# Hybrid retention, RG-LRU and PEER layer on 8 cores: the recurrent projections go ahead of the retention projections in each unit of the main half

**Profile.** How to read it: one execution, slowest core, us unless ns; L and a number is a source line. 1 busy time by engine, 2 the same in 40 slices (tenths; PEclk the granted TensorE clock), 3 DMA queues, 4 the chain that set the end, 5 groups by cost and what they waited for, 6 DMA issues and landing times.

```text
span 3193.5 us, 44272 instructions; the slowest of 8 cores (3168.5 to 3193.5 us)
## 1 busy us (share of the span) xinstructions
PE 2934.4 (92%) x15480; PEld 1425.3 (45%) x15480; DVE 1472.5 (46%) x2703; ACT 948.0 (30%) x1615; POOL 161.6 (5%) x257
## 2 busy tenths in 40 slices
PE   4787999998989899999989898998999999999998
PEld 2343455544445444444444444443444444444443
DVE  3576455655454210577667766730122333233224
ACT  4677455555034332233333333331100000000002
POOL 0000000000000000000000000000000000000000
PEclk9899999999999999999999999999999999999999
DMA  8565657567764834547856786689566668766743
GB/s 192 93 104 89 101 85 106 79 98 122 134 112 66 154 97 80 109 90 143 155 98 140 142 153 104 138 157 178 164 141 166 152 139 202 171 154 163 184 80 132
DMA packets 305397, 412.42 MB, mean 129 GB/s; under 512 B 156448, under 2 KB 231200, under 8 KB 289312
## 3 DMA queue, kind: packets, MB, share of 16 engines
q0 software_dynamic: 121952, 223.36, 44.7%
q1 hardware_dynamic: 47424, 144.28, 13.4%
q10 hardware_dynamic: 135808, 41.95, 7.0%
HBM read 553.21 MB, written 79.69 MB: 198 GB/s over the span
## 4 chain that ended last, share of the span: by engine, by line
PE 69%; DVE 12%; ACT 7%; issue 6%; DMA 5%; DVEq 0%; ACTq 0%; SPq 0%; POOL 0%; POOLq 0%
PE ps L580 38%; PE ps L795 28%; DVE hot L1390 2%; DMA w<-w_ret 2%; DMA wmq<-w_xqT 2%; PE ps L761 1%; DVE hot L1395 1%; DMA ut<-peer_u 1%; PE ps L589 1%; DVE xc L1173 1%; DVE scr L1316 1%; ACT xna L834 1%; DVE vals L1314 1%; DVE vals L1324 1%; ACT r L920 1%
## 5 line engine op out<-in xcount | busy, mean ns | idle before, releaser
L580 PE MATMUL ps<-xnT,ut 128*128 128x512 bf16 x4096 | 939.3, 385 | 10.9 <-DMA ut<-peer_u 10.9
L795 PE MATMUL ps<-vt,wch 128*128 128x512 bf16 x4096 | 884.2, 379 | 0.0
L795 PEld LDWEIGHTS ps<-vt,wch 128*128 128x128 bf16 x4096 | 400.8, 98 | 483.3
L580 PEld LDWEIGHTS ps<-xnT,ut 128*128 128x128 bf16 x4096 | 397.6, 99 | 461.8 <-issue 39.5
L580 PE MATMUL ps<-xnT,w 128*128 128x512 bf16 x2048 | 452.0, 380 | 11.8 <-DMA w<-w_ret 7.8
L1449 DVE TENSOR_TENSOR hacc<-ps,hacc 128x512 f32<-128x512 f32 x224 | 154.5, 691 | 494.3 <-PE ps L795 490.5
L580 PEld LDWEIGHTS ps<-xnT,w 128*128 128x128 bf16 x2048 | 197.7, 98 | 251.6 <-issue 23.1
L993 ACT ACTIVATE hs<-ps 128x512 bf16<-128x512 f32 x224 | 134.0, 598 | 555.3 <-PE ps L580 555.2
L1050 ACT ACTIVATE junkv<-hacc 128x2048 bf16<-128x2048 f32 x8 | 15.3, 1910 | 867.0 <-DVE hacc L1449 867.0
L1390 DVE TENSOR_TENSOR hot<-iota,slotK 128x1024 bf16<-128x1024 bf16 x256 | 176.9, 691 | 171.6 <-PE ps L761 97.0
L580 PE MATMUL ps<-xnP,w 128*128 128x512 bf16 x768 | 186.0, 400 | 22.2 <-DMA w<-w_lru 12.2
(11 more groups left out here) (199 smaller groups left out, 2407.6 us busy)
## 6 DMA issues: line engine op xcount, KB each, us to landing
ut<-peer_u POOLq DMA_DIRECT2D x128, 512.0 KB, 7.5
vt<-peer_v POOLq DMA_DIRECT2D x32, 2048.0 KB, 15.7
gate_d<-gst ACTq DMA_DIRECT2D x8, 4096.0 KB, 43.2
act_d<-hs SPq DMA_DIRECT2D x112, 256.0 KB, 6.9
grow<-gate_d SPq DMA_DIRECT2D x28, 1024.0 KB, 15.1
wch<-act_d SPq DMA_DIRECT2D x7, 4096.0 KB, 27.9
w<-w_ret POOLq DMA_DIRECT2D x24, 1024.0 KB, 12.7
xs<-xw SPq DMA_DIRECT2D x16, 1024.0 KB, 10.8
```

Source lines behind the costliest of these rows:

```text
L580: mm = pe.matmul(dst, lhsT=lhsT, rhs=rhs, start=i == 0, stop=i == last)
L795: mm = pe.matmul(psum[B.bank(key)][:, :], lhsT=wch[c % 2][:, b, n * 128:(n + 1) * 128], rhs=vt[dc % 2][:, b, :], start=b == 0, stop=b == 15)
```

**Starting point.**

| what | value |
|---|---|
| time, median of 3 runs | 3200.71 us (3196.1 to 3494.6) |
| profiled execution, its own time | 3195.03 us |
| its span, slowest core (all cores 3168.5 to 3193.5) | 3193.5 us |
| granted TensorE clock, all cores | 0.974 to 0.978 |
| PE busy / DVE busy / ACT busy | 92% / 46% / 30% |
| one unit of the main half, from the transposes of one unit's keys (536.53 us) to the next one's (565.15) | 28.6 us |
| convolution: ACT's two reads of the bank, then DVE's three taps | 1.3 us, 2.47 us |
| group norm's statistics on DVE (551.32 to 553.42) | 2.1 us |
| ACT's four steps L918 to L923 without the table load (555.25 to 558.42) | 3.2 us |
| DVE's two products and scan (559.10 to 562.11) | 3.0 us |
| DVE's rotation, four steps (562.03 to 564.90) | 2.9 us |

**Task.**

```python
def hybrid_layer(h, mem, ...):
    xn = rms_norm(h, mix_norm_g)
    proj = xn @ w_in                                  # 2048 -> 6 x 1024
    q, k, v, g, xb, yb = jnp.split(proj, ...)
    q = rotary(q.reshape(b, s, RET_HEADS, RET_HEAD_DIM), pos)
    k = rotary(k.reshape(b, s, RET_HEADS, RET_HEAD_DIM), pos) * (RET_HEAD_DIM ** -0.5)
    ret = head_group_norm(chunkwise_retention(q, k, v), ret_gn_g)
    ret = silu(g) * ret
    lru = rg_lru_group(xb, yb, ...)
    h = h + jnp.concatenate([ret, lru], axis=-1) @ w_out
    h = h + memory_cross_attention(rms_norm(h), rms_norm(mem), w_xq, w_xk, w_xv, w_xo)
    h = h + peer_ffn(rms_norm(h), ...)                # 16384 experts, top 16 of 8 heads
    return h

def rg_lru_group(xb, yb, ...):
    xc = causal_depthwise_conv4(xb) + conv_b
    r = sigmoid(xc @ w_rg + b_rg)                     # block diagonal, 8 blocks of 128
    i = sigmoid(xc @ w_ig + b_ig)
    log_a = 8.0 * r * log_sigmoid(lru_lambda)
    u = sqrt(-expm1(2.0 * log_a)) * (i * xc)
    hseq = associative_scan(a = exp(log_a), u)        # h_t = a_t h_(t-1) + u_t
    return rms_norm(hseq * gelu(yb), lru_norm_g)
```

**Patch.** In each unit the projections come in the order `x y k v q g` instead of `k v q g x y`; the lag of every step stays. The weight tiles are loaded in the same order: the recurrent tile first. Nothing else differs, and the same instructions are issued for the same data.

```diff
     for u in range(16):
         i, st = u // 2, 2 + u % 2
         ...
+        wide(("x", st, i), (0, ("conv", st, i)), (1, ("xcb", st, i)), (2, ("gates", st, i)), (2, ("exps", st, i)), (3, ("scan", st, i)))
+        wide(("y", st, i), (0, ("gelu", st, i)), (3, ("ymul", st, i)), (4, ("yf", st, i)), (5, ("ss", st, i)))
         wide(("k", st, i), (0, ("rot", "k", st, i)))
         wide(("v", st, i), (0, ("vT", st, i)), (1, ("ktr", st, i)), (2, ("sC", st, i)), (3, ("states", st, i)))
         wide(("q", st, i), (0, ("rot", "q", st, i)), (1, ("sA", st, i)), (3, ("sB", st, i)), (4, ("gn", st, i)),
              (5, ("rs", st, i)), (5, ("yn", st, i)), (7, ("rt", st, i)))
         wide(("g", st, i), (0, ("gt", st, i)))
-        wide(("x", st, i), (0, ("conv", st, i)), (1, ("xcb", st, i)), (2, ("gates", st, i)), (2, ("exps", st, i)), (3, ("scan", st, i)))
-        wide(("y", st, i), (0, ("gelu", st, i)), (3, ("ymul", st, i)), (4, ("yf", st, i)), (5, ("ss", st, i)))
         order.append(("mk", u, 0))
         wide(("mk", u, 1))
...
     for i in N8:
+        tiles.append((("xy", i), w_lru[i], w8[2], (2,), ("y", 3, i)))
         tiles.append((("kv", i), w_ret[i, :, :, 0:256], w8[0], (0,), ("v", 3, i)))
         tiles.append((("qg", i), w_ret[i, :, :, 256:512], w8[1], (1,), ("g", 3, i)))
-        tiles.append((("xy", i), w_lru[i], w8[2], (2,), ("y", 3, i)))
         for u in (2 * i, 2 * i + 1):
             tiles.append((("m", u), w_mem[u], w8[3], (3,), ("mk", u, 1)))
```

**Forecast.** TensorE was taken to bound the old 28.5 us units, and a 31.0 us chain from the recurrent input the new ones. Units 40 us plus seam 10 minus tail 3 made 47 us; predicted 3249 us, 3226 to 3271.

**Outcome.** The edit cost 1.8% of the run time.

The changed kernel takes 3260.0 us, against 3200.7 us before: a ratio of 1.0177, with a 95% interval of 1.0161 to 1.0192. That is slower by 57 us by the ratio, clear of the noise and under 2%. The others took 3251.3, 3253.6 and 3260.0 us with the changed kernel and 3196.1 to 3201.7 us with the one before. The changed kernel's profiled execution has a span of 3252.0 us on the slowest core (3219.4 to 3252.0), at a granted TensorE clock of 0.968 to 0.973.

What follows compares the result with a forecast made beforehand.

Steps and rivals of the forecast that it cites:

- The mechanism: Main-half units: the keys' 1.48 us wait goes, but four ScalarE table loads make one chain ending at 31.0 us.
- main term: In the 16 units of the main half: 2.5 us more a unit, 40 us in all.
- The chain, step by step: In one unit, from the recurrent input: convolution ends at 7.6 us, exponentials and load 20.5, query rotation 27.1, unit 31.0.
- The seam: Before the main half: first tile's buffer comes free at 313.9 us, not 303.8, so the half begins about 10 us later.
- The tail: After the last unit: some 3 us less waiting, since the recurrent chain ends earlier.
- the wait of the values for the bank of the keys: In each unit: values need the keys' bank and wait for the keys' rotation, about 2.5 us.
- The risk that was named: In the units: waits of 2 to 3 us might lower TensorE's granted clock, taking the loss past 2%.
- The other side: ScalarE's loads don't grow, chain falls below TensorE's work, seam and a bank wait stay: about 3210 us, no change.

**Why the prediction was right, and where its terms were off.**

The forecast was 3249 us (3226 to 3271) and a small loss; 3260.0 us were measured (3251.3 to 3260.0), 1.77% more than before (1.61 to 1.92). The mechanism was the one forecast, and its main term came out at 49 us where 40 were forecast. The forecast's terms add up to 47 us, so to 3247.7 us; why it said 3249 it doesn't tell.

**The main cause.** In the changed order ScalarE meets the group norm's root (a logarithm and an exponential) between the gelu and the gates' tanh. In the old order the gates' steps came in the slot behind the memory projection and the root one slot later; in the new order both fall into the slot behind the next unit's keys, and there the sort by `rank` puts root and heads first. The unit of the main half then is as long as one chain through ScalarE, VectorE and TensorE: convolution, group norm, table load, root and normalised heads, table load, tanh of the gates, exponentials with a table load, scan, rotation of the queries, scores. That chain takes 31.6 us, where TensorE's own work takes 27 us and a unit took 28.6 us before; the main half grew from 460.2 to 509.5 us. Putting root and heads behind the exponentials, and nothing else, brought it back to 462.4 to 464.1 us and the kernel to 3204.6 us. Putting them ahead of the gates in the old order of the projections made that kernel slower by 2.6% (3289.0 us). So the loss in the main half is that of the steps' order on ScalarE, which the new order of the projections changed in passing; the rest of the loss is the seam's. With both undone and the projections still in the new order the kernel took 3197.3 to 3205.9 us, 1.0001 times the kernel before.

**The chain, step by step.** The forecast added it up from the durations of the trace before, from the start of the recurrent input. Against the unit at 551.62 us of the changed kernel:

| end of | forecast | measured |
|---|---|---|
| convolution | 7.6 | 7.55 |
| group norm's statistics | 9.7 | 9.56 |
| normalised heads, with a load | 13.5 | 13.46 |
| tanh of the gates, with a load | 16.1 | 16.03 |
| exponentials, with a load | 20.5 | 20.36 |
| scan | 23.6 | 23.54 |
| product with the gate | 24.2 | 24.40 |
| rotated queries | 27.1 | 27.20 |
| next unit's start | 31.0 | 31.39 |

**The term that was too small.** The forecast said 2.5 us a unit, 40 us in all; measured are 3.0 us a unit and 49 us in the main half. About 0.3 us of it are the scores and the memory groups at the end (4.19 us from the rotated queries to the next unit, taken as 3.9), and 0.1 us was lost up to the rotated queries. The rest is in every second unit: those of the first of the two stages take 31.6 to 32.3 us, the others 31.3 to 31.4. In the first stage VectorE copies three columns of history behind the taps, and the group norm's statistics start 2.68 us after the first tap and not 2.39. In three of these seven units one or two more steps of VectorE start late, by 0.3 to 0.6 us in all (in one of them the scan, 0.59 us after its second product and not 0.24); no run shows why. The unit from which the forecast read its durations belonged to the second stage, and in the kernel before the two stages' units don't differ by more than 0.1 us in most of the half.

**The seam.** The forecast said 10 us, since the buffer of the first tile comes free 10 us later. Measured are 7.8 us between the medians. Two errors partly cancelled, so that this term came near by luck. The tile landed 11.3 us after its issue on the slowest core, not 17; why it was faster than the first tile before, no run shows. And on half of the cores the first tile had been there in time before (idle 0 to 1.8 us); there the idle time grew by 7.5 to 12.7 us, on the others by 2.9 to 5.6 us. Exchanging the two buffers took the idle time to at most 1.0 us on every core and the kernel to 3242.4 and 3250.4 us, though on four cores the keys then wait 4.8 to 6.4 us for their tile.

**The tail.** 3 us less waiting were forecast, 2.0 us were measured (13.1 to 11.1 us).

**The waits that don't count.** The forecast named the wait of the values for the bank of the keys, about 2.5 us, and it is there: 42.9 us in 16 units. But it is no part of the sum. With the gates in banks of their own it vanished, and the main half took 511.6 to 514.6 us and the kernel 3254.9 us, since the chain's end stayed where it was and TensorE waited 35.7 us for the copy of the values in its place. This holds while the chain is the longer one. With root and heads behind the exponentials a bank wait of 1.9 us is the only wait of TensorE that is left in nearly every unit: the rotation of the keys starts when TensorE has made them, and the unit's 28.6 us are TensorE's own work and that wait.

**The risk that was named.** The forecast feared that waits of 2 to 3 us lower TensorE's granted clock. It did fall after some of those waits: groups of 7.07 us took 8.5 to 8.75 us in four of the eight units up to 583 us. It cost nothing where like can be compared with like, as the chain hid it: of these two units, both of the second stage, the first had such a group (8.51 us) and the other had not (each row: the window, its length, busy time of PE, PEld, DVE, ACT and POOL, then the granted clock, DMA share and GB/s):

```profile
362.22:393.54 31.32, 28.18 (x167) 14.66 (x165) 17.04 (x34) 19.01 (x30) 3.52 (x4) 0.95 0.69 104
425.16:456.48 31.32, 26.74 (x168) 14.31 (x166) 16.37 (x31) 19.01 (x30) 3.37 (x4) 1.00 0.78 110
```

TensorE is busy for 1.4 us longer in the first, and both take 31.32 us.

**The other side.** Had ScalarE's loads not grown, the forecast said, the time would be about 3210 us. The run with root and heads behind the exponentials is that case: two loads a unit, 3204.6 us.

The Trainium skill, "ScalarE: Activation LUTs", section "Table sets: the hidden batching unit", says that functions are loaded as named sets, that one set holds both logarithm and exponential and another exponential and tanh, and that calls should be batched by set. The traces agree: with the logarithm between gelu and tanh there are four loads a unit, otherwise two.

**What to carry to other kernels.**

When steps hang on a list of groups by lag, a move of the groups also reorders the steps on every other engine: write the new order of each engine down, and look first at the functions that ScalarE calls in turn. Follow the chain over all engines around one period with the durations of the trace; here the period was that chain while it was the longest, and without it the busiest engine's own work with the one wait that came straight out of its own groups. A wait of the busiest engine is only worth something if it ends the period. Read the durations from one unit of each kind, and the first load after a seam on every core, not on the slowest alone.

**What the runs showed of the hardware that was not expected.**

- The place of a table load moves with what was loaded before. With four loads a unit the exponentials L918 and L920 run without a load of their own behind the tanh, and the load stands ahead of the logarithm (L922); in the kernel before, with two loads a unit, it stands ahead of L918. The number a unit stays as forecast.
- In these rows a switch costs its 1.28 us and no more: the load at 565.09 follows the heads, which end at 565.08, and the tanh starts at 566.38. The Trainium skill, "ScalarE: Activation LUTs", section "What ACT_TABLE_LOAD costs", adds a drain of about 1.38 us to each switch; no such time stands in these rows, and the measurement decides.
- TensorE's clock doesn't answer to like waits in a like way. After a wait of 2.56 us the stretch from 376.18 to 379.70 us ran at a mean granted clock of 0.58, so mostly at the lower of its two levels (1.2 and 2.4 GHz); after one of 2.86 us the stretch from 407.80 to 411.30 stayed at 1.00 (same view and columns as above), and after another wait of 2.56 us, at 439.12, the group took its 7.07 us. What tells them apart stays open.

```profile
376.18:379.70 3.52, 3.52 (x10) 1.32 (x11) 0.66 (x1) 3.42 (x5) 0.00 (x0) 0.58 0.27 56
...
407.80:411.30 3.50, 3.50 (x17) 1.60 (x18) 0.65 (x1) 3.39 (x5) 0.00 (x0) 1.00 0.00 0
```
